# Two product-key expert layers in one kernel: a third set of shared-partition tokens, and expert tiles loaded in pairs

## What was changed

A third set of 4 tokens is gathered, so 108 gathers stand against 104 and 148 dense columns against 152; the gate groups go from 38 to 37. The sets are prepared in the order 0, 2, 1, and the third reuses `htok` and the upper part of `work`. The pace of gathers in the down phase goes from one per 59/20 to one per 53/20 `down` tiles. Expert tiles are loaded two at a time: 1 MB with 8 KB a partition in place of 512 KB with 4 KB, from tables that the host lays out in pairs (`v` has a table of its own now), so the ring holds 4 pairs, a wait for arrival stands at every second tile and a slot is refilled when both of its tiles are used. The tiles loaded ahead come in 8 pairs. Three small tables of the selection get SBUF of their own.

```diff
-SHARED, SETS = 4, 2
-FRONT = GATHERED + SHARED
+SHARED, SETS = 4, 3
+FRONT = GATHERED + 2 * SHARED
+SET_ORDER = (0, 2, 1)
-SHARED_TOKENS_AFTER = (4, 8)
+SHARED_TOKENS_AFTER = (4, 8, 12)
+RING_UPS = tuple(e for e in range(NKEYS) if e not in AHEAD_UPS)
+UP_PAIRS, DOWN_PAIRS, AHEAD_PAIRS = len(RING_UPS) // 2, NKEYS // 2, AHEAD // 2
@@ plan
-        order = [("u", e) for e in range(NKEYS) if e not in AHEAD_UPS] + [("v", e) for e in range(NKEYS)]
-        for side, e in order:
-            LOADS.append((side + name[-1], e, unit, 1))
-            unit += 1
+        for side, pairs in (("u", range(AHEAD_PAIRS, AHEAD_PAIRS + UP_PAIRS)), ("v", range(DOWN_PAIRS))):
+            for at in pairs:
+                LOADS.append((side + name[-1], at, unit, 2))
+                unit += 2
@@ load
+    table = {"dense": "dense", "u": "ut" + what[-1], "v": "vt" + what[-1]}[what if what == "dense" else what[0]]
+    dst = k.ring[:, slot:slot + size, :].rearrange("p a n -> p (a n)")
+    sp.dma_start(dst, k.args[table][at, :, :]).then_inc(k.w_loaded[slot], 16)
@@ peer_layer, sync
-                       + [(k.pre, e + 1) for e in range(NB) if e not in AHEAD_UPS]
-                       + [(k.w_used, e + 1) for e in range(NB)], after=load_ahead)
+                       + [(k.pre, RING_UPS[2 * c + 1] + 1) for c in range(UP_PAIRS)]
+                       + [(k.w_used, 2 * c + 2) for c in range(DOWN_PAIRS)], after=load_ahead)
@@ gpsimd
-                        pool.wait_ge(k.w_used.sem, k.w_used.at(59 * (p - late - 1) // 20))
+                        pool.wait_ge(k.w_used.sem, k.w_used.at(53 * (p - late - 1) // 20))
@@ tensor
                 def down(e):
-                    arrived(k, pe, NC2 + NR + e)
+                    if e % 2 == 0:
+                        arrived(k, pe, DOWNS_AT + e // 2)
...
-                    w = chunk(k, NC2 + NR + e)
+                    w = chunk(k, DOWNS_AT + e // 2)[:, e % 2 * D:(e % 2 + 1) * D]
@@ sum_front
-                    pe.wait_ge(k.added.sem, k.added.at(NP + SHARED))
+                    pe.wait_ge(k.added.sem, k.added.at(NP + 2 * SHARED))
@@ scalar
                     if p == late + 5:
                         shared_tokens(1)
+                        widen(SET_ORDER[2])
+                    if p == NP:
+                        act.wait_ge(k.dotted.sem, k.dotted.at(NP))
+                        shared_tokens(2)
```

More of the change, by code:

```diff
@@ L1034, in peer_layer @@
     LISTS, HALF = PH, PH // 2
-    NR = NKEYS - AHEAD
-    in_ring = lambda e: e - sum(1 for a in AHEAD_UPS if a < e)
+    UPS_AT, DOWNS_AT, NEXT_AT = NC2, NC2 + UP_PAIRS, NC2 + UP_PAIRS + DOWN_PAIRS
     GROUP, BUF = 4, 4
@@ L1043, in peer_layer @@
     mixed = [e for e in range(NB) if filled[e]]
[L1044 to L1050, removed]
+    slots = [e for e in range(GATES_FROM + 1, NB) if (e - GATES_FROM) % 2]
+    turn_at = slots.pop(Q - EARLY_PAIRS)
+    pairs_in = lambda e: [EARLY_PAIRS + slots.index(e)] if e in slots else []
     pair_after = lambda e: [p for p in range(EARLY_PAIRS) if PAIR_AT[p] == e] + list(pairs_in(e))
     scores_after = lambda n: [n // 4 - 1] if n % 4 == 1 and n > 1 else []
-    late = EARLY_PAIRS + (NB - GATES_FROM) // 2 - 1
+    late = EARLY_PAIRS + len(slots)
     with ExitStack() as ctx:
@@ L1096, in peer_layer @@
         assert all(e * DENSE <= i * D and e < GATES_FROM for i, e in enumerate(AHEAD_UPS))
-        best, best_f = above(LISTS, PK), above(LISTS, PK)
+        best, best_f = sb("best", [P, LISTS, PK])[:, :, :], sb("best_place", [P, LISTS, PK])[:, :, :]
         cand, code, left, best_code = above(HALF, NCAND), above(HALF, NCAND), above(HALF, NCAND), above(HALF, NBEST)
-        top, posf, tot = above(PH, PK), above(HALF, PK), above(2, PH)
+        top, posf, tot = sb("top_sums", [P, PH, PK])[:, :, :], above(HALF, PK), above(2, PH)
         found = above(HALF * 8 * NCAND)
@@ L1118, in peer_layer @@
         wide = work[:, 0:D]
-        htok_shared, acc_shared = (work[:, 2 * D:3 * D], htok_back[:, :]), (work[:, 3 * D:4 * D], extra[:, :])
+        htok_shared = (work[:, 2 * D:3 * D], htok[:, :], htok_back[:, :])
+        acc_shared = (work[:, 3 * D:4 * D], work[:, D:2 * D], extra[:, :])
         sq = work[:, 0:KD * TOK].rearrange("p (k t) -> p k t", t=TOK)
@@ L1137, in load_ahead @@
                 def load_ahead(c):
-                    if c < AHEAD:
-                        sp.dma_start(ahead_tile(c), k.args["ut" + layer][AHEAD_UPS[c], :, :]).then_inc(k.ahead_loaded[c], 16)
+                    if c % 2 == 0 and c // 2 < AHEAD_PAIRS:
+                        dst = flat[:, c * D:(c + 2) * D]
+                        sp.dma_start(dst, k.args["ut" + layer][c // 2, :, :]).then_inc(k.ahead_loaded[c // 2], 16)
                 sp.dma_start(rows[:, BUFFERS - 1, :], k.args["dense"][DENSE_AT["keys" + layer], :, :]).then_inc(k.keys_dma, 16)
-                refill(k, sp, NC2 + NR + NB, None,
+                refill(k, sp, NEXT_AT, None,
                        [(k.tile_ready, 2 * c + 2) for c in range(NC2)]
-                       + [(k.pre, e + 1) for e in range(NB) if e not in AHEAD_UPS]
-                       + [(k.w_used, e + 1) for e in range(NB)], after=load_ahead)
+                       + [(k.pre, RING_UPS[2 * c + 1] + 1) for c in range(UP_PAIRS)]
+                       + [(k.w_used, 2 * c + 2) for c in range(DOWN_PAIRS)], after=load_ahead)
                 if last:
@@ L1206, in up @@
                         i = AHEAD_UPS.index(e)
-                        pe.wait_ge(k.ahead_loaded[i], 16 * int(layer))
+                        if i % 2 == 0:
+                            pe.wait_ge(k.ahead_loaded[i // 2], 16 * int(layer))
                         w = ahead_tile(i)
                     else:
-                        arrived(k, pe, NC2 + in_ring(e))
-                        w = chunk(k, NC2 + in_ring(e))
+                        i = RING_UPS.index(e)
+                        if i % 2 == 0:
+                            arrived(k, pe, UPS_AT + i // 2)
+                        w = chunk(k, UPS_AT + i // 2)[:, i % 2 * D:(i % 2 + 1) * D]
                     w = w.rearrange("p (k n) -> p k n", n=P)
@@ L1254, in total, with shared_tokens @@
                                             start=kk == 0, stop=kk == KD - 1)
-                def shared_tokens(m):
-                    pe.wait_ge(k.widened.sem, k.widened.at(m + 1))
+                def shared_tokens(o):
+                    pe.wait_ge(k.widened.sem, k.widened.at(o + 1))
                     for n in range(2):
                         for i in range(4):
-                            ins = nc.tensor.transpose(k.bank[2 * m + n][:, i * P:(i + 1) * P],
+                            ins = nc.tensor.transpose(k.bank[2 * (o % 2) + n][:, i * P:(i + 1) * P],
                                                       wide[:, (4 * n + i) * P:(4 * n + i + 1) * P], k.const[:, C_ID])
@@ L1264, in flip_gathered @@
                 def flip_gathered():
-                    pe.wait_ge(k.copied.sem, k.copied.at(6))
+                    pe.wait_ge(k.copied.sem, k.copied.at(4 + 2 * SETS))
                     pe.wait_ge(k.summed.sem, k.summed.at(1))
@@ L1271, in sum_front @@
                 def sum_front():
-                    pe.wait_ge(k.added.sem, k.added.at(NP + SHARED))
+                    pe.wait_ge(k.added.sem, k.added.at(NP + 2 * SHARED))
                     for i in range(KD):
-                        at = i % 4 * P + GATHERED
-                        ins = nc.tensor.matmul(k.bank[i // 4][:, at:at + SHARED], acc_shared[0][:, i * P:(i + 1) * P],
-                                               k.const[:, C_QUARTER], start=True, stop=True)
+                        for m in range(2):
+                            at = i % 4 * P + GATHERED + m * SHARED
+                            ins = nc.tensor.matmul(k.bank[i // 4][:, at:at + SHARED], acc_shared[m][:, i * P:(i + 1) * P],
+                                                   k.const[:, C_QUARTER], start=True, stop=True)
                         if i % 4 == 3:
@@ L1282, in sum_back @@
                     for i in range(KD):
-                        nc.tensor.matmul(back_bank(i)[:, 0:SHARED], acc_shared[1][:, i * P:(i + 1) * P],
+                        nc.tensor.matmul(back_bank(i)[:, 0:SHARED], acc_shared[2][:, i * P:(i + 1) * P],
                                          k.const[:, C_QUARTER], start=False, stop=True, skip_group_check=True)
@@ L1347, in _ @@
                     for j in range(EARLY_TILES):
-                        c = NC2 + NR + NB + j // 2
+                        c = NEXT_AT + j // 2
                         if j % 2 == 0:
@@ L1463, in widen, with shared_tokens @@
                         .then_inc(k.widened.sem, 1)
-                def shared_tokens(m):
+                def shared_tokens(o):
                     for n in range(2):
-                        act.wait_ge(k.flipped.sem, k.flipped.at(2 * m + n + 5))
```

(30 more changed lines are left out.)

## The program it belongs to

```python
qh = (h @ w_q).reshape(t, PEER_HEADS, 2, PEER_HALF)
s = einsum('thcd,hcnd->thcn', qh, sub_keys)
s1, i1 = top_k(s[:, :, 0], 16);  s2, i2 = top_k(s[:, :, 1], 16)
cand = s1[..., :, None] + s2[..., None, :]            # 256 sums per head
top_s, pos = top_k(cand, 16);  eidx = cand_idx[pos]   # i1 * 128 + i2
g = softmax(top_s)
pre = einsum('cd,chkd->chk', h, u[eidx])              # u, v: 16384 x 1024, f32
coef = g * gelu(pre)
out = einsum('chk,chkd->cd', coef, v[eidx])
```

## Where the time went without the edit

| | |
|---|---|
| Median of three runs | 1925.98 us (1924.2 to 1943.0) |
| Profiled execution, span | 1925.2 us |
| PE busy | 1872.6 us, 97% |
| PE weight loads busy | 1756.6 us, 91% |
| DVE busy | 1253.7 us, 65% |
| ACT busy | 494.6 us, 26% |
| DMA, whole span | 619.66 MB, 322 GB/s on average |
| Matmuls with 152 columns | 4096 in `down`, 3584 + 512 in `up` |
| `down` of the first layer begins | 662.1 us |
| last `down` of the second layer | 1915.6 us |

### One profiled run, no edit

One profiled execution on the slowest core, in us unless ns is written; L12 is line 12 of the kernel. 1 busy time (PEld: TensorE's weight loads), 2 busy tenths in 40 slices (PEclk: granted clock), 3 DMA queues, 4 the chain that ended last, 5 costly groups with the idle time before them and its releaser, 6 DMA issues. The chain is left out here.

```text
span 1925.2 us, 33780 instructions
## 1 busy us (share of the span) xinstructions
PE 1872.6 (97%) x13147; PEld 1756.6 (91%) x13147; DVE 1253.7 (65%) x2927; ACT 494.6 (26%) x1709; POOL 362.3 (19%) x309
## 2 busy tenths in 40 slices
PE   8999999999999999999999989999999999999998
PEld 6877789999999999999988567899999999999998
DVE  6228465998888845434598974238997888544344
ACT  3013302324454411000311024012235454100002
POOL 0000000133333211111000640000333233111110
PEclk9999999999999999999999999999999999999999
DMA  7763378999999999999643120379999999999996
GB/s 307 284 241 142 125 269 340 402 415 401 414 409 415 413 407 414 414 414 413 227 159 131 66 99 1 110 284 388 416 398 409 410 414 415 404 414 414 413 414 249
DMA packets 125486, 619.66 MB, mean 322 GB/s; under 512 B 14941, under 2 KB 17149, under 8 KB 83473
## 3 DMA queue, kind: packets, MB, share of 16 engines
q1 hardware_dynamic: 91264, 382.77, 50.9%
q0 software_dynamic: 31344, 226.22, 28.7%
q10 hardware_dynamic: 2720, 8.52, 1.2%
HBM read 614.84 MB, written 2.62 MB: 321 GB/s over the span
## 5 line engine op out<-in xcount | busy, mean ns | idle before, releaser
L1246 PE MATMUL bank<-expert_coef,ring 128*128 128x152 f32 x4096 | 535.0, 293 | 5.5 <-DMA ring<-in_uv 5.4
L1246 PEld LDWEIGHTS bank<-expert_coef,ring 128*128 128x128 f32 x4096 | 530.3, 190 | 8.4 <-DMA ring<-in_uv 7.8
L1217 PE MATMUL bank<-h,ring 128*128 128x152 f32 x3584 | 481.9, 293 | 1.5 <-ACT expert_coef L1372 1.5
L1165 POOL DMA_INDIRECT expert_rows<-in_uv,pair_index x208 | 291.8, 1403 | 959.1 <-DVE pair_sum L1556 533.4
L1217 PEld LDWEIGHTS bank<-h,ring 128*128 128x128 f32 x3584 | 468.5, 190 | 1.9 <-issue 1.9
L1545 DVE CUSTOM_DVE_ANT_0 expert_rows<-expert_rows,h_tokens 128x1024 f32<-128x1024 f32 x192 | 234.3, 1220 | 205.3 <-DMA expert_rows<-in_uv,pair_index 204.9
L1556 DVE SCALAR_TENSOR_TENSOR pair_sum<-expert_rows,pair_coef,pair_sum 128x1024 f32<-128x1024 f32 x192 | 246.1, 1282 | 50.0 <-ACT pair_coef L1396 48.7
L1394 ACT ACTIVATE pair_act<-pair_dot 128x1 f32<-128x1 f32 x208 | 42.2, 203 | 660.7 <-DVE pair_dot L1545 660.6
L1181 PE MATMUL bank<-h,ring 128*128 128x128 f32 x1024 | 117.1, 275 | 0.0
L1181 PEld LDWEIGHTS bank<-h,ring 128*128 128x128 f32 x1024 | 116.0, 192 | 0.1
L1380 ACT ACTIVATE work<-work,choice 128x128 f32<-128x128 f32 x304 | 97.2, 406 | 0.0
(11 more groups left out here) (415 smaller groups left out, 2079.2 us busy)
## 6 DMA issues: line engine op xcount, KB each, us to landing
ring<-in_uv SPq DMA_DIRECT2D x256, 512.0 KB, 12.9
ring<-in_ut SPq DMA_DIRECT2D x224, 512.0 KB, 10.8
ring<-in_dense SPq DMA_DIRECT2D x92, 1024.0 KB, 4.8
expert_coef<-in_ut SPq DMA_DIRECT2D x32, 512.0 KB, 7.9
ada<-in_ada SPq DMA_DIRECT2D x8, 1024.0 KB, 23.8
ada_late<-in_ada ACTq DMA_DIRECT2D x7, 1024.0 KB, 4.7
ada_late<-in_ada SPq DMA_DIRECT2D x5, 1024.0 KB, 11.6
ada<-in_ada POOLq DMA_DIRECT2D x4, 1024.0 KB, 16.0
```

The source lines that it names most:

```text
L1165: pool.indirect_dma_start(rows[:, p % BUFFERS, :], None, table, bass.IndirectOffsetOnAxis(pindex[:, p:p + 1], 0))\
L1217: ins = nc.tensor.matmul(k.bank[e % 4][:, 0:DENSE], w[:, kk, :], k.h[:, kk, SPREAD_END:TOK], start=kk == 0, stop=kk == KD - 1)
L1246: ins = nc.tensor.matmul(down_bank(i), w[:, i * P:(i + 1) * P], A[:, e, :], start=e == 0 and i % 3 == 0, stop=e == NB - 1, skip_group_chec ...
```

## Timing with the edit

The edit cost 0.86% of the run time.

The changed kernel takes 1942.4 us (median of 11 runs, 1937.1 to 1944.6) against 1924.2 us for the kernel before (11 runs beside them, 1921.4 to 1943.0; two of these took 1942.6 and 1943.0 us, the others 1928.2 us or less). The ratio is 1.0086, 95% interval 1.0067 to 1.0106: slower by 0.9%, some 17 us. The profiled execution spans 1941.5 us against 1925.2 us, so 16.3 us are to be found in the two traces.

What follows compares the result with a forecast made beforehand. DMA and TensorE were both taken to be at their limit in the expert layers; 20 us of gathers less 12 to 18 us back, against some unsized slack, gave no change: 1924 us, range 1901 to 1944 us.

Steps and rivals of the forecast that it cites:

- DMA is saturated and TensorE hardly waits.: Expert layers: DMA share 1.02 at 411 to 413 GB/s; TensorE waits 5.5 us before down, 1.5 us before up matmuls.
- Fewer columns save 27 us on TensorE, and the saving turns into waits of about that size.: Both expert layers: 4 of 152 columns fewer save 3.3 ns on each of 8192 instructions; ring waits grow by about that.
- 20 us of bytes, 12 to 18 us back by the larger pieces, so +2 to +8 us on DMA.: Expert-layer DMA: 8.4 MB of added gathers cost 20 us; 8 KB pieces speed tile loads by 1.5 to 2.6%.
- Against it stands some slack: End of the first expert layer: loads of the next stage share it and can come later; no size given.
- Pairs and the extra wait cost a few microseconds, hidden.: Ring freed more coarsely by pairs, one more wait before early down tiles: few microseconds at most, hidden if DMA paces.

## Review

### Why the prediction was wrong

The forecast was no change, 1924 us; measured were 1942.4 us, 0.9% slower. The main cause is that the four added gathers of each layer, 8.4 MB in all, go through a DMA that was already full, and all of them in the down phase: up to down tile 120 that phase became 22.5 us longer over both layers, while the up phases became 14.5 us shorter, which leaves 8.0 us. The larger pieces of the tile loads paid for about half of the gathers. The second cause, as large (7.8 us), is behind down tile 120, where DMA is no longer the limit: the doubled run of four-column matmuls and the fall of TensorE's clock after it.

- **"DMA is saturated and TensorE hardly waits."** Right as a reading. From the first down matmul to the transposes after tile 120 the kernel before moved 105.5 MB at 412 GB/s in 256 us; the changed one 110.9 MB at 417 GB/s in 267 us. Taking 4.6 MB of tile loads a layer away, with all gathers kept, shortened the stretch from 267.5 and 267.7 to 258.9 and 258.2 us, and brought the kernel from 1942.4 to 1927.3 us. So in the changed kernel bytes set the length of this stretch. In the kernel before they did not yet: the pair loads alone, with DMA at 419 GB/s and as full, shortened up and down phases up to tile 120 by only 2.1 and 4.4 us, because TensorE was the floor.
- **"Fewer columns save 27 us on TensorE, and the saving turns into waits of about that size."** The price was right: a matmul instruction fell from 129.2 to 125.8 ns, 3.4 ns against the 3.3 of the prediction (whose 127 ns averaged over shorter instructions too). The waits were half right. In the up phases the saving came back as time, 6.3 and 8.2 us. In the down phases it was lost, and the waits of the down matmuls for tiles went from 5.4 to 21.1 us. One sum over the whole layer hid this, since the up phase issues 63 gathers in both kernels and the down phase 45 in place of 41.
- **"20 us of bytes, 12 to 18 us back by the larger pieces, so +2 to +8 us on DMA."** The terms were about right as prices at a full DMA. The third set alone, with 4 KB pieces, made up and down phases up to tile 120 longer by 10.0 and 7.7 us (1950.3 us in all, 25 us more). With 8 KB pieces the same stretches were 4.7 and 3.3 us longer than before, 8 us together, the upper end of the sum. The rate rose by 2% from 720 to 800 us (413 to 421 GB/s) and by 1.2% over the stretch up to tile 120 (412 to 417).
- **"Against it stands some slack", and so 1924 us.** This step failed. I set the sum of +2 to +8 us off against loads of the next stage that could come later, with no row for it. The stretches up to tile 120 came out 8 us longer together, and nothing was taken off that elsewhere: the stages between the layers were 2.6 us longer, not shorter (their spread over the other traces, 389.4 to 396.5 us, is larger than that).
- **The missing term: the end of the down phase.** The third set adds 16 four-column matmuls a layer behind tile 120, and the prediction has no term for them, nor for TensorE's clock. Behind tile 120 all transfers of the layer are issued, the ring drains and TensorE sets the time. There the stretch to the last down matmul went from 24.0 to 27.1 us and from 20.4 to 25.1 us. Leaving out the second set's 16 small matmuls brought it to 23.6 and 20.0 us (and the median to 1934.7 us, with a ratio to the kernel before of 1.0081, 1.0054 to 1.0108, too wide to tell 8 us by itself), so about 8 us of the loss are there. Part of it is the matmuls themselves (32 took 3.7 to 4.9 us where 16 took 1.9), the rest is the clock: over that stretch its mean was below 1.00 in eight of the ten layers traced with 32 in a row, and in one of the eight with 16. Why it falls in some layers and not in others is open.
- **"Pairs and the extra wait cost a few microseconds, hidden."** Right for the pairs: alone they took 1922.0 us against 1924.9, no difference beyond the interval. The extra wait was a few microseconds, 5.8 us over both layers, but whether it was hidden is not settled: moving the tokens' transposes to later tiles removed it and shortened the two stretches up to tile 120 by 1.6 and 2.1 us, and runs in which nothing there had changed differ by as much.

8.0 us up to tile 120, 7.8 us behind it and 0.4 us elsewhere make up the 16.3 us between the two profiled executions, but for rounding. The stages ahead of the first layer and between the layers moved by -2.1 and +2.6 us; no run was spent on those. Nor was one spent on moving some of the added gathers into the up phase, so what their place costs is not shown.

The Trainium skill, "TensorE: Matmul & The Clock Gate", Part 1, says that the array's clock depends on how busy TensorE has lately been and has a half-rate and a full state. The trace agrees on the two levels: the mean granted clock was 0.55 from 1912 to 1917 us, with 23 matmuls in 5 us there against 44 in the next 5 us at 1.00. By the profile's count TensorE was busy all through, before the fall too, so that count does not foretell it.

### What to carry to other kernels

When two resources are full together, moving work from one to the other gains nothing unless the receiving one gets cheaper by the whole of what it takes over: add up the bytes of each phase by itself and divide by its rate, and do not book slack without a row that shows it. Then look at the end of the phase by itself, since the resource that sets the middle may be idle there and every small instruction on the other one counts in full. Larger pieces were worth 8 us where DMA was the limit and some 3 us, within the interval, where it was not, so an edit's worth has to be read in the kernel that it will stand in.

### What the runs showed of the hardware

- Tile loads of 8 KB a partition beside gathers of 8 KB rows ran at 419 GB/s from 700 to 900 us (420 to 421 from 720 to 800 us), with 108 gathers and with 104; 4 KB tile loads beside the same gathers ran at 414 GB/s in both cases. The size of the pieces, the number of loads and the layout of the tables changed together.
- A gather of 16 rows in place of 128 left the DMA engines as busy (share 1.08) for 2 us at 209 GB/s, where 421 GB/s are usual: fewer rows are not proportionally fewer microseconds.
- 32 matmuls of four columns in a row (4.9 us) were followed by a granted clock of 0.55 for 5 us, although the profile counts TensorE as busy all through; after 16 (1.9 us) the clock stayed at 1.00 in seven layers of eight.
- A wait of TensorE for 3.0 us in the down phase was followed by a mean clock of 0.66 from 684 to 694 us in one trace; waits of 2.9 and 2.3 us at the same place in two others were not.
